# Mean squares by one full product, roots on ScalarE, and five weight transfers spaced out

## What was changed

The sums of squares are now made by a product whose stationary operand is a full 128x128 matrix of 1/D, so that the mean square of a token lands on all partitions at once. ScalarE takes the square root with EPS as bias, from PSUM, and VectorE the reciprocal. The transposes, the reduction on VectorE and the powers on GpSimd for this norm are gone; the tables of ScalarE change to Sqrt and back to Sigmoid twice. The first half of the own sums stands ahead of the first convolution product, the second half within it. The three groups of `rstd_b` are 16, 512 and 512 tokens. Weight pieces 18 to 22 wait for the evacuation of units 8 to 12, one each.

```diff
+    QC_LAST_FREED = QC_PIECES[QC_FIRST] + NR
...
-        RB_GROUPS = [(0, 4), (4, 8), (8, XT)]
+        RB_GROUPS = [(4, 2 * BANK, T), (7, BANK, 2 * BANK), (4, 0, BANK)]
...
             def load_piece(n):
+                if QC_LAST_FREED <= n < QC_LAST_FREED + 5:
+                    sp.wait_ge(unit_evac, FIRST + 2 + n - QC_LAST_FREED)
...
-            pool.memset(ones[:, :], 1.0).then_inc(consts, 1)
+            pool.memset(ones[:, :], 1.0 / D).then_inc(consts, 1)
...
-            pool.wait_ge(x_var, 2)
-            pool.tensor_tensor(root[:, 0:XT - 1], var[:, 0:XT - 1], half[:, :].to_broadcast([P, XT - 1]), ALU.pow).then_inc(x_root, 1)
...
+            def spread_root(group):
+                bank, c0, c1 = RB_GROUPS[group]
+                act.wait_ge(sum_ready, group + 1)
+                act.activation(rstd_b[:, c0:c1], ps[:, bank, 0:c1 - c0], ACT.Sqrt, bias=eps[:, 0:1]).then_inc(rb_root, 1)
...
-            act.wait_ge(own_spread, 1)
-            act.activation(rstd_own[:, :], ps[:, OWN_BANK, 0:OWN], ACT.Copy).then_inc(own_rstd, 1)
+            act.wait_ge(own_sums, 1)
+            act.activation(rstd_own[:, :], ps[:, OWN_BANK, 0:OWN], ACT.Sqrt, bias=eps[:, 0:1]).then_inc(own_root, 1)
+            act.activation(junk[:, 0:1], idle[:, 0:1], ACT.Sigmoid)
...
+            act.activation(junk[:, 0:1], idle[:, 0:1], ACT.Sqrt)
             for group in range(len(RB_GROUPS)):
-                spread(group)
+                spread_root(group)
+            act.activation(junk[:, 0:1], idle[:, 0:1], ACT.Sigmoid)
...
-            dve.tensor_reduce(out=own_sum[:, :], in_=own_sq[:, :, :].rearrange("p k t -> p t k"), axis=mybir.AxisListType.X,
-                              op=ALU.add).then_inc(own_added, 1)
...
+            dve.wait_ge(own_root, 1)
+            dve.reciprocal(rstd_own[:, :], rstd_own[:, :]).then_inc(own_rstd, 1)
...
                 if i < 3:
-                    dve.wait_ge(rb_done, i + 1)
+                    dve.wait_ge(rb_done, len(RB_GROUPS))
...
+            for n, (_, c0, c1) in enumerate(RB_GROUPS):
+                dve.wait_ge(rb_root, n + 1)
+                dve.reciprocal(rstd_b[:, c0:c1], rstd_b[:, c0:c1]).then_inc(rb_done, 1)
...
+            def own_token_sums(part):
+
+                pe.wait_ge(consts, 3)
+                pe.wait_ge(own_squared, part + 1)
+                for k in range(part * KD // 2, (part + 1) * KD // 2):
+                    last = pe.matmul(ps[:, OWN_BANK, 0:OWN], ones[:, :], own_sq[:, k, :], start=(k == 0), stop=(k == KD - 1))
+                if part:
+                    last.then_inc(own_sums, 1)
...
             def token_sums():
 
                 pe.wait_ge(summed, KD - 1)
                 pe.wait_ge(u_scaled, CH)
-                for t in range(XT):
-                    r = tile_rows(t)
-                    last = pe.matmul(ps[0:r, SUM_BANK, t:t + 1], square_sum[:, t * P:t * P + r], ones[:, 0:1], start=True, stop=True)
-                last.then_inc(sum_ready, 1)
...
+                pe.wait_ge(q_scaled, 1)
+                for n, (bank, c0, c1) in enumerate(RB_GROUPS):
+                    if n == 2:
+                        pe.wait_ge(rb_root, 1)
+                    pe.matmul(ps[:, bank, 0:c1 - c0], ones[:, :], square_sum[:, c0:c1], start=True, stop=True).then_inc(sum_ready, 1)
...
+                    if n == 0 and k == KD // 2:
+                        own_token_sums(1)
                     last = pe.matmul(dst, w[:, k, :], x_own_t[:, k, 0:cols], start=(k == 0), stop=(k == KD - 1))
...
+            own_token_sums(0)
             for n in range(QC_FIRST):
                 conv_or_query(n)
-                if n == 0:
-                    own_token_sums()
-                if n == 1:
-                    spread_own()
...
-            for group in range(len(RB_GROUPS)):
-                spread_scale(group)
```

More of the change, by code:

```diff
@@ L167, in hybrid_block @@
         ones = keep("ones", [P, P])
-        own_sum = keep("own_sum", [P, OWN])
+        eps = keep("eps", [P, 1])
         rstd_own = keep("rstd_own", [P, OWN])
-        own_var = keep("own_var", [P, 2])
-        own_root = keep("own_root", [P, 2])
         junk = keep("junk", [P, D], BF16)
@@ L216, in hybrid_block @@
         consts, floor_done, idle_ready = sem("consts"), sem("floor_done"), sem("idle_ready")
-        squared, summed, sum_ready, x_var, x_root, rb_used, rb_done = sem("squared"), sem("summed"), sem("sum_ready"), sem("x_var"), sem("x_root"), sem("rb_used"), sem("rb_done")
-        own_scaled, own_squared, own_added, own_sums = sem("own_scaled"), sem("own_squared"), sem("own_added"), sem("own_sums")
-        own_vars, own_roots, own_spread, own_rstd = sem("own_vars"), sem("own_roots"), sem("own_spread"), sem("own_rstd")
+        squared, summed, sum_ready, rb_root, rb_done = sem("squared"), sem("summed"), sem("sum_ready"), sem("rb_root"), sem("rb_done")
+        own_scaled, own_squared, own_sums, own_root, own_rstd = sem("own_scaled"), sem("own_squared"), sem("own_sums"), sem("own_root"), sem("own_rstd")
         split_hi, lo_dve = sem("split_hi"), sem("lo_dve")
@@ L352, in hybrid_block @@
         Z_BANKS, AV_BANK, SUM_BANK, Q_BANKS, OWN_BANK = (2, 3, 4), 7, 7, (4, 7), 5
-        RB_BANKS = (4, 7, 4)
         GU_BANKS, D_BANKS = (2, 3, 4), (0, 1)
         WARM_START, WARM_H = 16, 2
-        RB_GROUPS = [(0, 4), (4, 8), (8, XT)]
+        RB_GROUPS = [(4, 2 * BANK, T), (7, BANK, 2 * BANK), (4, 0, BANK)]
         block = ctx.enter_context(nc.Block())
@@ L421, in _ @@
             pool.memset(half[:, :], -0.5).then_inc(consts, 1)
-            pool.wait_ge(consts, 4)
+            pool.memset(eps[:, :], EPS).then_inc(consts, 1)
+            pool.wait_ge(consts, 5)
             def inverse_root(mean_of, scale, rows, n, dst, var_done, root_done):
@@ L428, in inverse_root @@
                 pool.tensor_tensor(dst, var[0:rows, n:n + 1], half[0:rows, :], ALU.pow).then_inc(root_done[0], 1)
-            pool.wait_ge(own_vars, 2)
-            pool.tensor_tensor(own_root[:, 0:1], own_var[:, 0:1], half[:, :], ALU.pow).then_inc(own_roots, 1)
-            pool.tensor_tensor(own_root[0:HALO, 1:2], own_var[0:HALO, 1:2], half[0:HALO, :], ALU.pow).then_inc(own_roots, 1)
-            pool.wait_ge(x_var, 2)
-            pool.tensor_tensor(root[:, 0:XT - 1], var[:, 0:XT - 1], half[:, :].to_broadcast([P, XT - 1]), ALU.pow).then_inc(x_root, 1)
-            r = tile_rows(XT - 1)
-            pool.tensor_tensor(root[0:r, XT - 1:XT], var[0:r, XT - 1:XT], half[0:r, :], ALU.pow).then_inc(x_root, 1)
             pool.wait_ge(ln_mean, 1)
@@ L490, in _ @@
             act.wait_ge(idle_ready, 1)
-            act.activation(junk[:, 0:1], idle[:, 0:1], ACT.Sigmoid)
+            act.activation(junk[:, 0:1], idle[:, 0:1], ACT.Sqrt)
             for n in range(2):
@@ L495, in _ @@
                 act.activation(own_sq[:, ks, :], own_raw[:, ks, :], ACT.Square).then_inc(own_squared, 1)
-            act.wait_ge(own_spread, 1)
-            act.activation(rstd_own[:, :], ps[:, OWN_BANK, 0:OWN], ACT.Copy).then_inc(own_rstd, 1)
+            act.wait_ge(consts, 5)
+            act.wait_ge(own_sums, 1)
+            act.activation(rstd_own[:, :], ps[:, OWN_BANK, 0:OWN], ACT.Sqrt, bias=eps[:, 0:1]).then_inc(own_root, 1)
+            act.activation(junk[:, 0:1], idle[:, 0:1], ACT.Sigmoid)
             def query_hi(n, c0, c1):
@@ L691, in _ @@
             own_scale(4, 8)
-            dve.wait_ge(own_squared, 2)
-            dve.tensor_reduce(out=own_sum[:, :], in_=own_sq[:, :, :].rearrange("p k t -> p t k"), axis=mybir.AxisListType.X,
-                              op=ALU.add).then_inc(own_added, 1)
-            dve.wait_ge(own_sums, 1)
-            dve.tensor_scalar(own_var[:, 0:1], ps[:, SUM_BANK, 0:1], 1.0 / D, EPS, ALU.mult, ALU.add).then_inc(own_vars, 1)
-            dve.tensor_scalar(own_var[0:HALO, 1:2], ps[0:HALO, SUM_BANK, 1:2], 1.0 / D, EPS, ALU.mult, ALU.add).then_inc(own_vars, 1)
+            dve.wait_ge(own_root, 1)
+            dve.reciprocal(rstd_own[:, :], rstd_own[:, :]).then_inc(own_rstd, 1)
             TAPS_BEFORE = [3, 7, 7, 7, 3, 7, 8, 8, 8, 8, 3, 8, 8, 8, 8, CH * taps] + [0] * 2
```

## The program it belongs to

```python
hn = _rmsnorm(h, mix_norm_g[i])            # h * rsqrt(mean(h*h) + EPS) * g
proj = einsum('bld,dc->blc', hn, w_in[i])  # q, k, v, ca, cg
attn = stick_breaking_attention(q, k, v)   # 8 heads of 64
conv = conformer_conv(ca, cg, ...)         # GLU, 31 taps, LayerNorm, SiLU
h = h + einsum('blc,cd->bld', concat(attn, conv), w_out[i])
hn = _rmsnorm(h, ffn_norm_g[i])
h = h + einsum('blf,fd->bld', silu(hn @ w_gate) * (hn @ w_up), w_down[i])
h = _rmsnorm(h, final_norm_g)              # DEPTH is 1, D_MODEL 1024, 1040 tokens with the meta tokens
```

## Baseline

| | before |
|---|---|
| time, median of 3 (lowest, highest) | 303.49 us (302.87, 320.54) |
| profiled execution: time, span of the slowest core (3) | 306.25 us, 304.5 us |
| span, mean granted clock: cores 0 to 3, median | 304.2 us, 0.895 |
| span, mean granted clock: cores 4 to 7, median | 288.6 us, 0.992 |
| busy on core 3: TensorE, VectorE, ScalarE | 293.7, 229.7, 153.6 us |

### Its profile

One profiled execution on the slowest core, in us unless ns is written; L12 is line 12 of the kernel. 1 busy time (PEld: TensorE's weight loads), 2 busy tenths in 40 slices (PEclk: granted clock), 3 DMA queues, 4 the chain that ended last, 5 costly groups with the idle time before them and its releaser, 6 DMA issues.

```text
span 304.5 us, 4285 instructions; the slowest of 8 cores (286.1 to 304.5 us)
## 1 busy us (share of the span) xinstructions
PE 293.7 (96%) x1580; PEld 263.3 (86%) x1580; DVE 229.7 (75%) x371; ACT 153.6 (50%) x232; POOL 9.1 (3%) x23
## 2 busy tenths in 40 slices
PE   6899999999999999999999999999999999999991
PEld 2799999899999999999999998778888888888880
DVE  1579894588868777698785856679999999888713
ACT  2134880433234024330425467859988777777512
POOL 2100002000000000000000000011000000000001
PEclk9999999888888888888888888888889999999997
DMA  7999992082310202002012439799999999999501
GB/s 186 300 332 323 322 340 97 2 243 103 96 43 2 69 1 69 2 0 71 0 69 71 138 122 266 251 288 335 341 346 326 341 306 330 343 339 340 148 2 69
DMA packets 15716, 56.12 MB, mean 184 GB/s; under 512 B 1744, under 2 KB 1872, under 8 KB 15696
## 3 DMA queue, kind: packets, MB, share of 16 engines
q1 hardware_dynamic: 15408, 55.25, 56.1%
q10 hardware_dynamic: 288, 0.60, 0.8%
HBM read 55.32 MB, written 0.52 MB: 183 GB/s over the span
## 4 chain that ended last, share of the span: by engine, by line
PE 94%; DMA 2%; ACT 1%; DVE 1%; POOLq 0%; issue 0%; ACTq 0%; POOL 0%; DVEq 0%
PE ps L1006 26%; PE ps L1154 21%; PE ps L1176 10%; PE ps L968 8%; PE ps L988 8%; PE ps L1023 4%; PE ps L1081 4%; PE ps L1064 4%; PE ps L1044 3%; DMA raw<-weights 2%; PE ps L1060 2%; PE ps L1034 2%; PE ps L1163 1%; PE ps L936 1%; DVE h L897 0%; PE ps L1093 0%
## 5 line engine op out<-in xcount | busy, mean ns | idle before, releaser
L1006 PE MATMUL ps<-ht_hi,early 128*128 128x346 f32 (+1 forms) x288 | 80.1, 354 | 0.0
L1006 PEld LDWEIGHTS ps<-ht_hi,early 128*128 128x128 f32 x288 | 57.7, 218 | 1.1 <-issue 0.7
L1006 PE MATMUL ps<-ht_lo,early 128*128 128x346 f32 (+1 forms) x144 | 50.1, 348 | 0.0
L1154 PE MATMUL ps<-late,h_hi 128*128 128x512 f32 x128 | 41.8, 409 | 0.0
L669 DVE SCALAR_TENSOR_TENSOR conv<-u,par,conv 128x128 f32<-128x128 f32 x120 | 34.1, 346 | 0.5
L1006 PEld LDWEIGHTS ps<-ht_lo,early 128*128 128x128 f32 x144 | 31.6, 219 | 0.0
L1154 PEld LDWEIGHTS ps<-late,h_hi 128*128 128x128 f32 x128 | 25.1, 197 | 5.5 <-issue 0.2
L675 DVE TENSOR_TENSOR late<-raw,late 128x1024 fp32r<-128x1024 f32 x22 | 26.2, 1219 | 4.3 <-ACT late L478 4.0
L675 DVE TENSOR_TENSOR early<-raw,early 128x1024 fp32r<-128x1024 f32 x22 | 26.3, 1218 | 4.0 <-ACT early L478 4.0
L525 ACT ACTIVATE k_hi<-k_f 128x346 fp32r<-128x346 f32 (+1 forms) x12 | 5.8, 494 | 46.1 <-DVE k_f L716 46.0
L968 PE MATMUL ps<-x_own_t,raw 128*128 128x158 f32 (+1 forms) x192 | 25.5, 292 | 2.6 <-DMA raw<-weights 2.3
(11 more groups left out here) (173 smaller groups left out, 527.7 us busy)
## 6 DMA issues: line engine op xcount, KB each, us to landing
raw<-weights SPq DMA_DIRECT2D x55, 512.0 KB, 12.7
raw_v<-weights SPq DMA_DIRECT2D x13, 512.0 KB, 14.8
raw_w<-weights SPq DMA_DIRECT2D x9, 512.0 KB, 15.9
raw_floor<-weights SPq DMA_DIRECT2D x8, 512.0 KB, 16.3
xt_raw<-window_t SPq DMA_DIRECT2D x4, 520.0 KB, 8.7
raw_u<-weights SPq DMA_DIRECT2D x4, 512.0 KB, 14.4
raw_q<-weights SPq DMA_DIRECT2D x4, 512.0 KB, 15.4
xt_keys<-window_t SPq DMA_DIRECT2D x3, 520.0 KB, 12.6
```

What stands on the lines that cost most here:

```text
L1006: last = pe.matmul(ps[:, unit_bank(i), 0:cols], w[s][:, k, :], ht[m][:, k, c0:c0 + cols], start=(k == 0 and s == m == 0), stop=(k == KD - ...
L1154: last = pe.matmul(ps[:, GU_BANKS[f % 3], :], ht2[s][:, 2 * j + k, :], w[m][:, k, :], start=(j == k == 0 and s == m == 0), stop=(j == 3 an ...
```

## On the chip

The edit cost 1.5% of the run time.

The changed kernel takes 308.36 us (307.95 to 309.19) against 303.18 us for the kernel before on the same chip: a ratio of 1.015, 95% interval 1.0111 to 1.0189. It is slower, where 302.1 us was forecast.

What follows compares the result with a forecast made beforehand. TensorE was taken to bound the kernel before and after, busy 293.7 of 304.5 us. A 0.5 us loss and a 1.9 us gain made -1.4 us, from 303.5 to 302.1 us, range 297.5 to 304.5.

Steps and rivals of the forecast that it cites:

- the condition under which the removed transposes were counted as a gain: Between window sums and scores: roots ready before the first-unit products end, some 4 us after the sums; gain 1.86 us.
- its strongest way to a slower end: Ahead of pair 0's scores: reciprocals some 8 us, not 1, first evacuations after 58 us, not 56.9; about 305 us.
- Sums of the core's own tokens: Near the start: eight of sixteen passes fit the first-weights wait, eight cost 1.21 us against 0.69; net loss 0.5 us.
- Sums of the window's tokens: In the middle: two passes of 1040 columns take 1.99 us against the old 1.97 us; nothing gained.
- Removal of the transposes: After the window sums: the spread from 55.59 to 57.45 us disappears from TensorE, a gain of 1.86 us.
- Five spaced weight transfers: The five transfers, formerly a burst, are wanted late, so spacing them starves nothing.
- The fall of the granted clock on cores 0 to 3: During the old transfer burst: clock 0.84; expected to stay, since cores 4 to 7 take the burst at 0.99.
- its vanishing: The clock fall on cores 0 to 3 disappears, time going towards 290 us; chance one in eight.

Runs made afterwards that it cites:

- its repetition: The unaltered changed kernel run once more, on another chip beside the kernel before with reciprocals and the changed kernel with its waits filled: 311.08 us.

## Looking back

### Why the prediction was wrong

The prediction was 302.1 us from 303.5, a small gain; measured were 308.36 us against 303.18. The main cause of the slowdown is the reciprocals of the 1040 roots on VectorE: 6.8 us of them on one engine, ahead of the first evacuation of the key and value products. On a second chip the changed kernel with its transfers not spaced took 299.28 us, 1.010 of the kernel before, and the changed kernel with nothing but its reciprocals replaced by a plain multiplication took 291.47 us, 0.987 of it. These two differ by 7.8 us and also in the spacing, which alone, in the kernel before, gave a ratio of 0.998. The other way round, reciprocals put alone into the kernel before brought the same waits of TensorE and the same fall of its clock.

- **The step that failed: the condition under which the removed transposes were counted as a gain.** The prediction took 1.86 us off "if the roots are ready before the first-unit products end, some 4 us after the sums, which they should be". The roots on ScalarE were (0.69 us for 512 columns), the inverse was not. A reciprocal of 512 columns took 3.29 us, 6.4 ns a column, where a multiplication by a constant of the same tile took 0.43 us. The scale was ready at 63.96 us, the first units at about 60.3. The prediction named this very case as its strongest way to a slower end and put the reciprocals at 8 us in place of 1, against 6.8 measured, but its sum has no term for them. The Trainium skill, page "VectorE: DVE Perf Modes", section "First, the fixed hardware budget", says that a reciprocal is an iterative divide with a repeat count of 8. The trace agrees: 3.29 / 0.43 is 7.7.
- **That way out was also priced too low, at about 305 us.** That is about 3 us above the forecast, for the scores having to wait. It compared with first evacuations at 56.9 us on core 3, whose sums ran into a stretch of 0.50; measured from the start of the sums the first evacuation comes at 7.8 us there, at 6.3 us on a core at full clock, and at 8.7 us after the change. In the trace there are three waits (0.54, 1.72 and 2.03 us), because the score banks are freed behind a chain that begins with the late evacuations, and with them comes a stretch of TensorE at 0.50, the 1.2 GHz level, until about 78 us. Filling the waits with dummy products removed that stretch and gave 3.0 us back between the sums and the end of the loop. The Trainium skill, page "TensorE: Matmul & The Clock Gate", section "What's actually happening", tells of the two levels and that idleness brings the lower one. The runs agree: the same kernel with the same late evacuations keeps 1.00 once TensorE is given something to do.
- **Sums of the core's own tokens, a net loss of 0.5 us: right.** They took 1.08 us of TensorE behind the first weights in place of 0.69 us, a loss of 0.4 us.
- **Sums of the window's tokens, nothing gained: off by 0.4 us.** They took 1.54 us and not 1.99. The estimate came from passes of 158 columns at 0.96 ns a column; the new sums, most of them passes of 512 columns, took 0.74 ns.
- **Removal of the transposes, a gain of 1.9 us: right in mechanism, but hidden.** Without the reciprocals it took 13.8 us from the window's sums to the loop against 15.8 before, a gain of 2.0 us with the sums included; with them it took 19.4 us.
- **Five spaced weight transfers starve nothing: right.** Spaced alone in the kernel before they gave a ratio of 0.9981 (0.9947 to 1.0014).
- **The fall of the granted clock on cores 0 to 3 was expected to stay.** The stretch of 0.81 over the loop did not come back after; two others came, on all eight cores, from about 17 us and from about 202 us. A chance of one in eight was given to its vanishing, at 290 us; what came was neither. On the second chip, where no profiled execution has a stretch of 0.81, the change with early transfers cost 1.0% (0.2 to 1.8%), so the slowdown does not need these stretches.

Still open is how much the stretches of 0.81 add to the 1.5% of the first comparison. On cores without any, the changed kernel took 19.4 + 100.4 us from the sums to the end of the loop and the kernel before 15.8 + 98.7, which is 5.3 us less. That this is near the 5.2 us of the first comparison is partly luck, as the stretches of 0.81 lay at other places and had other lengths before and after. There the loop took 10.2 us less on the slowest core after than before, since its stretch had moved off it, and all before and behind the loop took longer, part of it for that reason. No run set them apart: they come and go with the chip and the execution, in the kernel before and with its reciprocals too. Whether the changed kernel draws them more often is not settled either. In the first comparison all four of its executions had all cores at a mean clock of 0.93 or less; on a third chip at least two cores were under 0.91 in all six, against five of seven of the kernel before and four of five of the kernel before with reciprocals.

### What to carry to other kernels

An inverse root over whole rows is priced by its slowest element-wise step. Here VectorE's reciprocal cost 7.7 times a multiplication, so spreading first and then inverting 1040 columns on all partitions is dear. The kernel before raised the 9 columns that held the same numbers to the power -0.5 ahead of the spread; that took 2.2 us of GpSimd, while TensorE went on with its products. A side engine off the critical path becomes the path as soon as a step of several microseconds is put between two of its deadlines; count what is left between the moment its input is ready and the moment its output is wanted. And a stop of TensorE can be paid twice: on the core where it was measured there were 3.4 us of waits, and the stretch at the lower clock that came with them cost 3.0 us more.

### What the runs showed of the hardware

- The kernel before has its own stretch of 0.50, which is gone with the full-width products. Behind the nine one-column products of its sums, two of the eight cores dropped to 0.50 in the first trace (core 3 from about 52 to 55.5 us), and four of eight with the transfers spaced; those cores took 17.4 us from sums to loop, the others 15.7 to 15.9. TensorE counted as busy all through these products. With 16 and 512 columns in place of one, no core dropped there in any of the five traces with the new products, eight cores each.
- 0.81 is neither of the two levels. The Trainium skill, "TensorE: Matmul & The Clock Gate", section "Seeing it yourself", has a peak-current limiter that gives a whole die 13/16 of the clock, which is 0.8125, and holds it while the load lasts. The value agrees. The extent does not: in the changed kernel's first trace cores 4 and 5 returned to 1.00 by 36 us and cores 6 and 7 of the same die at about 53 us, and in its repetition only cores 6 and 7 were at 0.81. Nor does the duration: the stretches ended at about 34, 53, 224 and 285 us with TensorE still busy.
- The tables of ScalarE cost 1.28 us a change, as the trace shows at 58.24 us, and none of TensorE's waits names them.
